# Seven block products in the last layer's down projection too, with the sums written over used-up rows

### What is the reference?

```python
def _layer(x, pool_hist, conv_hist, ffn_hist, pos0, g1, w_in, ..., g2, w_up, w_fconv, b_fconv, w_down):
    h = _rmsnorm(x, g1)
    z = h @ w_in                       # (b, T, 2048): u, v, p, gate_b, gate_c, h_c
    ...
    x = x + jnp.concatenate([y_a, y_b, y_c], axis=-1) @ w_out
    h2 = _rmsnorm(x, g2)
    up_ext = jnp.concatenate([ffn_hist, h2 @ w_up], axis=1)     # (b, T+2, 2*2816)
    upc = _causal_dwconv3(up_ext, w_fconv) + b_fconv
    g, a = jnp.split(upc, 2, axis=-1)
    x = x + (jax.nn.silu(g) * a) @ w_down                       # w_down (2816, 1024)
    return x, ...

# reference(): DEPTH = 4 layers, then
    y_prompt = _rmsnorm(xp, final_g)
    y_sample = _rmsnorm(xs, final_g)
```

### Which lines change?

The last layer of tiles 1 to 4 now uses seven block products as well (`down_in_place`), 308 matmuls. The products come in the order 1, 5, 2, 3, 6, 7, 4, with the two column halves swapped, and the sums of the hidden rows are written over hidden rows that no later product reads: GpSimd forms the one for product 5 during the up projection (the last one after it), VectorE those for 6 and 7 once products 5 and 1 have read their rows, GpSimd those for product 4 once product 2 has. The additions to `x` are spread over VectorE and GpSimd. Tile 0's last layer forms and stores its weight sums too, through one staging area in place of two. ScalarE's mixer waits for the last product's end, and at the first layer of tile 1 for the last store.

```diff
--- before.py
+++ after.py
@@ -112,15 +112,26 @@
+DN_PLACE = [(c, q) for c in (1, 5, 2, 3, 6, 7, 4) for q in range(4)]
...
-    return n >= DEPTH and n % DEPTH < DEPTH - 1
+    return n >= DEPTH
+def closing(n):
+    return n % DEPTH == DEPTH - 1
+def products(n):
+    return DN_PLACE if closing(n) else DN_SEVEN
...
-    return seven(n) and pos >= P_DN and LEFT[DN_SEVEN[pos - P_DN][0]] <= S4
+    return seven(n) and pos >= P_DN and LEFT[products(n)[pos - P_DN][0]] <= S4
@@ -132,7 +143,7 @@
 SUM_ORDER = {0: [0, 2, 4, 6, 1, 3, 5, 7], 1: [1, 3, 0, 5, 2, 7, 4, 6]}
-BLEND_AT = {-1: (0, 1), 7: (2,), 11: (3,)}
+BLEND_AT = [{-1: (0, 1), 7: (2,), 11: (3,)}, {-1: (0,), 3: (1,), 7: (2,), 11: (3,)}]
@@ -229,7 +240,7 @@
     w_dn_d = din("w_dn_r", [DEPTH, KC, 2, 128, BLK])
-    seven_d = nc.dram_tensor("w_seven", [DEPTH - 1, KC // 2, 128, 4 * BLK], F16, kind="Internal").ap()
+    seven_d = nc.dram_tensor("w_seven", [DEPTH, KC // 2, 128, 4 * BLK], F16, kind="Internal").ap()
@@ -310,6 +321,7 @@
     stage = xbuf[1][:].rearrange("p a b -> p (a b)").bitcast(F16)[:, 0:8 * BLK].rearrange("p (a b c) -> p a b c", a=2, b=4)
+    stage_end = cv.t[:].bitcast(F16)[:, s_f[0][0][0] // 2:s_f[0][0][0] // 2 + 4 * BLK].rearrange("p (b c) -> p b c", b=4)
     org = [0]
@@ -384,7 +396,7 @@
         if seven(n):
-            return ("pdn", n) + DN_SEVEN[pos - P_DN]
+            return ("pdn", n) + products(n)[pos - P_DN]
         return "pdn", n, 1, (pos - P_DN) // 2
@@ -400,7 +412,7 @@
         if seven(n):
-            c, q = DN_SEVEN[pos - P_DN]
+            c, q = products(n)[pos - P_DN]
             b = LEFT[c]
@@ -422,6 +434,15 @@
         return [hid[:, k, c0:c1] for k in (2 * i, 2 * i + 1) for c0, c1 in ((a0, a1), (b0, b1))]
+    def swapped(t, i):
+        b12, b11, b22, b21 = parts(t, i)
+        return b11, b12, b21, b22
+    def right_in_place(t, c, i):
+        b11, b12, b21, b22 = swapped(t, i)
+        return {1: b11, 2: b21, 3: b22, 4: b21, 5: b12, 6: b12, 7: b11}[c]
@@ -709,7 +730,9 @@
                     last_hid[j, 0] = p
-            if seven(n):
+            if seven(n) and closing(n):
+                down_in_place(t, l, n, last_hid)
+            elif seven(n):
                 down_seven(t, l, n, last_hid)
@@ -791,6 +814,54 @@
+        def down_in_place(t, l, n, last_hid):
+            w = (t.T - t.D[l]) // 2
+            where = {}
+            def product(c, q, ia, ib):
+                if ia == 0 and c in (1, 5, 6, 7):
+                    where[c, q] = take(*{1: ("xd", n, q, 11), 5: ("xpart", n, q, 12), 6: ("u2", n, q), 7: ("xd", n, q, 21)}[c])
+                elif ia == 0:
+                    where[c, q] = where[{2: 1, 3: 5, 4: 7}[c], q]
+                b = where[c, q]
+                bank_of["pdn", n, c, q] = b
+                pos = P_DN + DN_PLACE.index((c, q))
+                pe.wait_ge(*at(*slot(n, pos)))
+                wv = wview(n, pos)
+                if c == 2:
+                    pe.wait_ge(*at("p1", n, q))
+                if c == 3:
+                    pe.wait_ge(*at("xpart", n, q, 22))
+                if c == 4:
+                    pe.wait_ge(*at("xd", n, q, 22))
+                for i in range(ia, ib):
+                    if c == 1:
+                        pe.wait_ge(*at("hid", n, last_hid[2 * i, 1]))
+                    elif c == 2:
+                        pe.wait_ge(*at("hid", n, last_hid[2 * i + 1, 1]))
+                    elif c == 3:
+                        pe.wait_ge(*at("hid", n, last_hid[2 * i + 1, 0]))
+                    elif c == 5:
+                        pe.wait_ge(*at("mixp", n, i, 1))
+                    else:
+                        pe.wait_ge(*at("mixp" if c == 4 else "mixv", n, i, {6: 2, 7: 3, 4: 4}[c]))
+                    if (c, q, i) == (4, 2, 5):
+                        ones(dn_norm(n, 0))
+                    mm = eng.matmul(ps[:, b, 0:w], wv[:, i * 128:(i + 1) * 128], right_in_place(t, c, i),
+                                    start=c in (1, 5, 6, 7) and i == 0, stop=i == NPAIR - 1, skip_group_check=c in (2, 3, 4))
+                if ib == NPAIR:
+                    mm.then_inc(*up("pdn", n, c, q))
+            if not t.last:
+                for i in range(2):
+                    ones(("n1", n + 1, i))
+            for c, q in DN_PLACE[:2]:
+                product(c, q, 0, NPAIR - 1)
+            for c, q in DN_PLACE[:2]:
+                product(c, q, NPAIR - 1, NPAIR)
+            for c, q in DN_PLACE[2:]:
+                product(c, q, 0, NPAIR)
         direct(("n1", 0, 0), first_sq, 0)
@@ -849,7 +920,9 @@
             if n:
-                act.wait_ge(*at("pdn", n - 1, *((3, 3) if seven(n - 1) else (1, KC - 1))))
+                act.wait_ge(*at("pdn", n - 1, *(products(n - 1)[-1] if seven(n - 1) else (1, KC - 1))))
+            if n == DEPTH:
+                act.wait_ge(*at("put1", n - 1, 3))
                 if not t.first:
@@ -994,6 +1067,9 @@
             gate(len(plan) - 1)
+            if seven(n) and closing(n):
+                down_in_place(t, l, n)
+                return
             if seven(n):
@@ -1029,6 +1105,31 @@
                 summed(1, k)
+        def down_in_place(t, l, n):
+            w = (t.T - t.D[l]) // 2
+            if not t.last:
+                for i in range(2):
+                    root(("n1", n + 1, i))
+            for q in range(4):
+                act.wait_ge(*at("hid", n, len(plan_of(t, l)) - 3))
+                act.wait_ge(*at("pdn", n, 1, q))
+                eng.activation(out=fscr[q // 2][0][:, q % 2, 0:w], in_=ps[:, bank_of["pdn", n, 1, q], 0:w], func=AF.Copy).then_inc(*up("p1", n, q))
+            for q in range(4):
+                act.wait_ge(*at("xd", n, q, 11))
+                square(dn_norm(n, 1), q, 2 * q)
+            for q in range(4):
+                act.wait_ge(*at("xu", n, q, 12))
+                square(dn_norm(n, 0), q, 2 * q)
+            for q in range(4):
+                act.wait_ge(*at("xd", n, q, 22))
+                square(dn_norm(n, 0), 4 + q, 2 * q + 1)
+            act.wait_ge(*at("xd", n, 0, 21))
+            square(dn_norm(n, 1), 4, 1)
+            root(dn_norm(n, 0))
+            for q in range(1, 4):
+                act.wait_ge(*at("xd", n, q, 21))
+                square(dn_norm(n, 1), 4 + q, 2 * q + 1)
@@ -1200,23 +1301,28 @@
                                              op1=ALU.add).then_inc(*up("tap", n, p, t_))
-                if seven(n) and p >= 2 * NFRONT + 3 and p % 2 and p < len(plan) - 1:
+                if seven(n) and not closing(n) and p >= 2 * NFRONT + 3 and p % 2 and p < len(plan) - 1:
                     i = (p - 3 - NFRONT) // 2
...
                         mix(t, n, i)
+            if seven(n) and closing(n):
+                down_in_place(t, l, n, x)
+                return
             if seven(n):
...
                 return
-            sums_too = t.first and l < DEPTH - 1
+            sums_too = t.first
             if sums_too:
...
                     sample_rows()
-                for q in BLEND_AT[-1]:
+                if l == DEPTH - 1:
+                    dve.wait_ge(*at("hid", n, len(plan) - 1))
+                for q in BLEND_AT[l == DEPTH - 1][-1]:
                     blend(l, q)
@@ -1226,7 +1332,7 @@
                 if sums_too:
-                    for q in BLEND_AT.get(g, ()):
+                    for q in BLEND_AT[l == DEPTH - 1].get(g, ()):
                         blend(l, q)
@@ -1301,14 +1407,64 @@
+        def down_in_place(t, l, n, x):
+            w = (t.T - t.D[l]) // 2
+            def grow(q, part, c, name="xd"):
+                m, gi = 2 * q + part // 10 - 1, 1 - (part % 10 - 1)
+                c0, c1 = dn_cols(n, gi)
+                dve.wait_ge(*at("pdn", n, c, q))
+                if c in (4, 7):
+                    dve.wait_ge(*at("xu", n, q, part))
+                eng.tensor_tensor(out=x[:, m, c0:c1], in0=ps[:, bank_of["pdn", n, c, q], 0:w], in1=x[:, m, c0:c1],
+                                  op=ALU.add).then_inc(*up(name, n, q, part))
+            def second(q):
+                dve.wait_ge(*at("p1", n, q))
+                dve.wait_ge(*at("pdn", n, 6, q))
+                eng.tensor_tensor(out=fscr[q // 2][1][:, q % 2, 0:w], in0=ps[:, bank_of["pdn", n, 6, q], 0:w], in1=fscr[q // 2][0][:, q % 2, 0:w],
+                                  op=ALU.add).then_inc(*up("u2", n, q))
+            for i in range(2):
+                if not t.last:
+                    scale(("n1", n + 1, i), 0, KC)
+                grow(2 * i, 22, 5, "xpart")
+                grow(2 * i + 1, 22, 5, "xpart")
+            for i in range(NPAIR):
+                b11, b12, b21, b22 = swapped(t, i)
+                dve.wait_ge(*at("mixp", n, i, 1))
+                dve.wait_ge(*at("pdn", n, 5, 3))
+                eng.tensor_tensor(out=b12, in0=b22, in1=b12, op=ALU.subtract).then_inc(*up("mixv", n, i, 2))
+            for i in range(NPAIR):
+                b11, b12, b21, b22 = swapped(t, i)
+                dve.wait_ge(*at("mixv", n, i, 2))
```

(76 more changed lines are left out.)

### Where does the old version spend its time?

The page is one execution under the profiler, slowest core; times in us unless marked ns, Lnnn a source line. Parts: engine busy times, 40 slices in busy tenths (PEclk is TensorE's granted clock), DMA queues, the critical chain, the costliest instruction groups (busy, mean ns, idle before and its releaser), DMA issues.

```text
span 5289.1 us, 87087 instructions; the slowest of 8 cores (5276.8 to 5289.1 us)
## 1 busy us (share of the span) xinstructions
PE 5201.6 (98%) x29216; PEld 2781.2 (53%) x29256; DVE 3650.0 (69%) x4755; ACT 2292.4 (43%) x3589; POOL 2602.3 (49%) x2613
## 2 busy tenths in 40 slices
PE   7999999999999999999999999999999999999998
PEld 3555666655555555555555555555554555555554
DVE  5757667585868675868676757676767657767675
ACT  3434335353535353434343444444444534444443
POOL 2434335455555544555555444546464536464643
PEclk9999999999999999999999999999999999999999
DMA  6576887756464755564656546555556466665654
GB/s 132 86 135 109 137 151 141 120 87 126 82 131 82 150 88 101 97 123 87 120 88 128 110 79 120 114 96 110 99 108 128 77 116 119 110 122 103 129 96 89
DMA packets 192563, 585.64 MB, mean 111 GB/s; under 512 B 22478, under 2 KB 43342, under 8 KB 190466
## 3 DMA queue, kind: packets, MB, share of 16 engines
q0 software_dynamic: 137232, 454.88, 51.9%
q1 hardware_dynamic: 54370, 124.21, 8.0%
q10 hardware_dynamic: 528, 0.98, 0.1%
HBM read 999.76 MB, written 35.05 MB: 196 GB/s over the span
## 4 chain that ended last, share of the span: by engine, by line
PE 91%; DVE 4%; DMA 2%; issue 1%; ACT 1%; POOL 0%; DVEq 0%; ACTq 0%; SPq 0%; POOLq 0%
PE ps L703 47%; PE ps L781 12%; PE ps L674 9%; PE ps L730 8%; PE ps L551 6%; PE ps L568 4%; PE ps L596 3%; PE ps L651 1%; DMA ring<-w_v_r 1%; DMA m_x<-xT 1%; DVE m_h L1060 1%; DVE m_yc L1167 1%; DMA ring<-w_dn_r 1%; DVE union L1135 0%; PE ps L517 0%
## 5 line engine op out<-in xcount | busy, mean ns | idle before, releaser
L703 PE MATMUL ps<-m_h,ring 128*128 128x450 bf16 (+3 forms) x14080 | 2544.2, 343 | 1.5 <-DVE m_h L1060 1.1
L703 PEld LDWEIGHTS ps<-m_h,ring 128*128 128x128 bf16 x14080 | 1366.7, 97 | 1170.8 <-issue 4.3
L1403 POOL TENSOR_TENSOR union<-union 128x896 f16<-128x896 f32 (+7 forms) x560 | 906.4, 1620 | 1065.5 <-ACT union L968 747.2
L990 ACT ACTIVATE union<-ps,cst_t 128x896 f32<-128x896 f32 (+7 forms) x1120 | 996.9, 904 | 884.9 <-POOL union L1403 611.7
L1198 DVE SCALAR_TENSOR_TENSOR union<-ps,cst_t,union 128x896 f32<-128x896 f32 (+7 forms) x1120 | 1014.5, 906 | 298.6 <-ACT union L990 297.7
L1201 DVE SCALAR_TENSOR_TENSOR union<-ps,cst_t,union 128x896 f32<-128x896 f32 (+7 forms) x1120 | 1021.5, 912 | 119.8 <-DVE union L1198 4.1
L825 ACT ACTIVATE m_yc<-m_x 128x448 f32<-128x448 f32 (+3 forms) x336 | 186.4, 557 | 754.5 <-DVE m_x L1272 427.0
L1060 DVE SCALAR_TENSOR_TENSOR m_h<-m_x,cst_t,m_rs 128x448 bf16<-128x448 f32 (+6 forms) x648 | 448.3, 753 | 85.7 <-ACT m_rs L834 84.4
L730 PE MATMUL ps<-union,ring 128*128 128x448 f16 (+3 forms) x2816 | 486.9, 335 | 7.6 <-DMA ring<-w_dn_r 7.6
L968 ACT ACTIVATE union<-union 128x896 f32<-128x896 f32 (+7 forms) x560 | 422.2, 754 | 162.5 <-DVE union L1201 135.4
L674 PE MATMUL ps<-m_yc,ring 128*128 128x448 bf16 (+6 forms) x2560 | 470.3, 343 | 16.3 <-DVE m_yc L1167 11.0
(11 more groups left out here) (121 smaller groups left out, 4098.3 us busy)
## 6 DMA issues: line engine op xcount, KB each, us to landing
ring<-w_up_r POOLq DMA_DIRECT2D x440, 512.0 KB, 6.3
ring<-w_dn_r POOLq DMA_DIRECT2D x272, 352.0 KB, 5.1
ring<-w_seven SPq DMA_DIRECT2D x192, 352.0 KB, 4.5
ring<-w_in_r POOLq DMA_DIRECT2D x120, 512.0 KB, 10.2
ring<-w_out_r POOLq DMA_DIRECT2D x80, 512.0 KB, 7.0
ring<-w_v_r POOLq DMA_DIRECT2D x40, 512.0 KB, 9.1
w_seven<-m_x SPq DMA_DIRECT2D x12, 1408.0 KB, 7.6
m_x<-xT SPq DMA_DIRECT2D x7, 1792.0 KB, 34.5
```

Source lines behind the costliest of these rows:

```text
L703: mm = eng.matmul(ps[:, b, 0:e_ - a + 2], wv[:, k, t_, :], h[:, k, a:e_ + 2], start=k == 0, stop=k == KC - 1)
L990: eng.activation(out=fscr[t_][fi][:, fh:fh + np_, 0:w], in_=ps[:, b:b + np_, 2:w + 2], func=AF.Identity, bias=C(O_BF + l * NCH + c), scale ...
L1403: eng.tensor_tensor(out=hid[:, j, cols[0][0]:cols[-1][1]].rearrange("p (a b) -> p a b", a=np_), in0=fscr[0][fi][:, fh:fh + np_, 0:w], in1= ...
```

### How fast was the old version?

| | |
|---|---|
| time, median of 2 runs | 5793.67 us (5391.77 and 6195.57) |
| the profiled execution's own time | 5290.65 us |
| its span (slowest core) | 5289.1 us; cores 5276.8 to 5289.1 us, mean granted clock 0.996 to 0.997 |
| TensorE busy | 5201.6 us, 98% |
| weight loads of TensorE (overlapped) | 2781.2 us, 53% |
| VectorE / ScalarE / GpSimd busy | 3650.0 (69%) / 2292.4 (43%) / 2602.3 us (49%) |
| chain that ended last | TensorE 91%, VectorE 4%, DMA 2% |

### What was expected?

TensorE, busy 98% of the span, was taken to bound the kernel: 5290.65 - 33 (matmuls removed) + 29 (waits) + 4 (tile 0's sums), about 5290 us; range 5250 to 5700, within 2% at 0.91.

### What happened to the run time?

Change in run time: +0.95%.

The kernel is slower by 1%: the ratio of its time to the time before is 1.0095, interval [1.0082, 1.0109]. The profiled execution has a span of 5343.0 us where it had 5289.1 (+53.9), cores 5309.4 to 5343.0. In many runs of either kernel the cores of one die ran at a lower clock, so the medians over all runs (5796.18 us after, 5292.27 before) are not comparable and the ratio leaves those runs out.

A forecast was written before the change was run, and what follows sets the result against it.

The forecast's parts named there:

- The waits forecast at 29 us: Last layers of tiles 1 to 4: late norm sum and late weights, 8 us in each of three tiles, about 5 in the last.
- 44 matmuls fewer are 8.4 us per tile: Last-layer down projection, tiles 1 to 4: 352 to 308 matmuls at 0.19 us each, 7.7 us in the last tile, 33 in all.
- GpSimd's queue holds the norm matmul for about 6 us: Down projection, product 4: GpSimd's queue ends its last norm addition at 61 us; TensorE reaches the norm matmul near 55.5.
- The eleven subtractions: GpSimd, inside the down projection: begin some 25 us after its start, take 1.04 us each, so last until 37 us.
- Late weights cost another 0 to 3 us: Next tile's first weights: issued only at 58 us, landing 6 to 10 us later, so TensorE waits another 0 to 3 us.
- Tile 0's weight sums cost about 4 us: Tile 0's last layer: a fourth set through one staging area adds VectorE operations and four stores, about 4 us.
- The slower end would be 5330 us, from GpSimd and VectorE slowing each other: Simultaneous subtractions slow each other; late norm and weights grow to 20 us a tile: 5330 us, still within 2%.

The follow-up runs named there:

- all the edits together: Changed kernel with product 6's eight additions and product 4's subtractions on VectorE, earlier first-half scaling, no tile 0 last-layer weight sums: ratio 1.0048, interval [0.9966, 1.0129].

### Why was the prediction wrong?

It forecast no real change: 33 us of matmuls saved and 33 us given back, 29 of it waits in the last layers of tiles 1 to 4 and 4 in tile 0, so 5290 us. The kernel became 1% slower, 5343 us in the profile: 87 us were given back. What failed is this sum of what is given back. The waits forecast at 29 us cost 48 with the slower clock behind them, tile 0's sums 15 and not 4, and the scaling of the first half of the output, for which the sum had no term, up to 22 on the slowest core. The main cause: the norm matmul inside the last group of products waits for a sum that GpSimd's queue delivers late, 10.9 us in each of tiles 1 to 3 and 7.3 in tile 4, 40 us that alone cancel the 33 saved. With the eight additions behind product 6 moved from GpSimd to VectorE, and nothing else changed, that wait was 2.2 us in tiles 1 to 3 and under 0.3 in tile 4, and a whole tile took 1085.5 us on one core, where it took 1089.4 before the change and 1094.1 after it.

- "44 matmuls fewer are 8.4 us per tile": right. 291 of the new matmuls ran in 55.21 us, 0.19 us each, without a gap. TensorE's busy time fell only 14.9 us in all, and not 33, because matmuls elsewhere ran at a lower clock (below).
- "GpSimd's queue holds the norm matmul for about 6 us": mechanism right, size wrong. The matmul was reached 55.2 us after the first product (forecast 55.5) and the subtractions ended at 36.7 (37), but the sum was there only at 66, not at 61 to 62. Three things were not in the forecast: GpSimd stood 2.7 us for ScalarE's squares between its additions (0.81 + 0.93 + 0.93), its pair of additions at 2090.11 took 0.4 us more, and VectorE's last step, a sum of two on-chip operands, took 2.48 us where it takes 0.63 undisturbed; it began at 2096.21, while GpSimd's pair of additions ran from 2095.99 to 2098.20:

```profile
2096.21 2.48 DVE L1175 TENSOR_TENSOR accb<-m_yc 128x448 bf16<-128x448 f32 x1 [4.50 <-POOL m_yc L1519]
```

  The Trainium skill, page "SBUF — State Buffer", section "SBUF: two separate sides", says that of a VectorE operation with two SBUF inputs and a GpSimd one that reads SBUF, the one that starts first has a shared port pair for its whole instruction, and the other is blocked. The trace agrees in that VectorE's step ended 0.5 us behind GpSimd's pair; it outlasted both additions, and not one.
- The eleven subtractions, which the forecast put first in GpSimd's queue, are the smaller part: done by VectorE they shortened the wait only from 10.9 to 7.0 us, as the additions behind them must wait for product 6 anyway.
- A term the forecast lacked: TensorE's clock after the wait. The 17 matmuls behind it took 4.76 us, 0.28 each, where 0.19 is usual:

```profile
2032.90:2087.00 54.10, 54.10 (x287) 1.00 0.60 135
2087.00:2099.00 12.00, 1.10 (x6) 0.70 0.56 92
2099.30:2104.00 4.70, 4.70 (x20) 0.72 0.98 155
```

  (changed kernel, core 2, by stretch: us, TensorE busy, granted clock, DMA share, GB/s.) The mean granted clock was 1.00 of 2.4 GHz ahead of the wait and 0.72 behind it, so part of that stretch ran at 1.2 GHz. That cost 1.5 us in tile 1, 2.4 and 2.7 in tiles 2 and 3, where the 17 took 5.67 and 5.90 us, and 1.7 in tile 4: 8.3 us. With it, tile 1 adds up: -8.4 + 10.9 + 1.5 = +4.0, measured +4.6.
- "Late weights cost another 0 to 3 us": they cost nothing. The first were issued 59.9 us after the first product (forecast 58), but TensorE, held up by the norm, needed them only at 71, and went into the next tile's matmuls without waiting. With the additions on VectorE it needed them at 62.5 us (issued at 51.2) and did not wait either.
- "Tile 0's weight sums cost about 4 us": they cost 15.1 us. No row stood behind the 4. The third and fourth set of sums wait until the store ahead of them has landed (8.0 and 11.8 us), TensorE waits 9.4 us more than before, and its clock falls. With those sums left out and the last layers fed with another layer's, the ratio fell from 1.0095 to 1.0059, and on one core the stage took 63.7 us, where it took 63.1 before the change and 77.7 after it.
- Not in the forecast at all: the scaling of the first half of the output now stands last in VectorE's order. At the end of the kernel both halves are scaled behind the last norm matmul, and its start to the end takes 21.2 us (5343.0 - 5321.77) where it took 12.9 (5289.1 - 5276.17): 8.3 us. TensorE's norm matmul and VectorE's scaling before the change, then after it:

```profile
5276.17 0.41 PE L517 MATMUL ps<-accb,ones_b 128*128 128x410 bf16 x1 [2.91 <-DVE accb L1074]
5278.02 4.54 DVE L1057 SCALAR_TENSOR_TENSOR m_x<-m_x,cst_t,m_rs 128x410 f32<-128x410 f32 x8 [2.00 <-ACT m_rs L834]
```

```profile
5321.77 0.33 PE L538 MATMUL ps<-accb,ones_b 128*128 128x410 bf16 x1 [2.93 <-DVE accb L1175]
5321.54 8.99 DVE L1158 SCALAR_TENSOR_TENSOR m_x<-m_x,cst_t,m_rs 128x410 f32<-128x410 f32 x16
```

  One tile earlier the first half's output store leaves late, ahead of the small store of v that tile 4's first layer must wait for: TensorE waits 12.3 us on core 2 and 7.1 on core 4, 2.6 and none before (on core 6 it waits in neither kernel), and on core 2 its granted clock was 0.61 over the next 8 us. Scaling earlier removed that wait, but the second half's norm then came late by 2.7 us per tile and 6.9 at the end, and a tile took some 4 us more; it moved the loss and did not heal it.
- "The slower end would be 5330 us, from GpSimd and VectorE slowing each other": slower it was, but hardly for that; the subtractions took 1.03 us each as before, and the blocked step is 1.9 us of the 10.9 in each of tiles 1 to 3.

The stages add to the whole: 15.1 + 15.2 (tiles 1 to 3) + 13.6 + 10.0 = 53.9 us. What stays open is the size of the best combination: with the additions on VectorE the time's interval, 0.9998 to 1.0075 of the kernel before, does not exclude a kernel as fast as before. That edit together with a cheaper way to tile 0's sums, and without the early scaling, was not run, and a place for the scaling that disturbs neither norm was not tried.

### What carries over to other kernels?

When an engine at 98% loses matmuls, follow the latest thing it must receive inside the new stage, and walk the sender's whole queue in its order, from the event that lets it begin: the queue behind that event counts, work ahead of it may fit in idle time. Look also at what the change puts behind everything else in an engine's order (here a scaling and with it a store), and in which later stage or at which end that is waited for. Where a staging area goes from two to one, count a transfer's landing time into every round: here two of the four sets waited 5.0 and 6.6 us for it.

### What did the runs show of the hardware?

A wait of 10.9 us on TensorE cost 1.5 us more after it in tile 1, as the clock granted over the next 4.7 us was 0.72, and up to 2.7 in the next tiles. Behind a wait of only 2.2 us, in the run with the additions on VectorE, 17 matmuls took 5.06 us and the clock was 0.69 over 5.5 us, so the price does not follow the length of the wait. There the clock was still 1.00 in the wait itself and 0.50, which is 1.2 GHz, from 2071 to 2073 us, with TensorE at work again since 2069.5. Behind 1.3 us, with all the edits together, the same 17 took 3.38 us at a clock of 1.00. VectorE's additions of two on-chip f32 operands of 128x448 took 2.10 to 2.31 us a pair where GpSimd worked alongside, and one took 0.63 us alone. A 64 KB store landed in 7.1 to 25.9 us, depending on when two 1792 KB stores had been issued ahead of it.
